# Last output projection in three column passes, each third of the second group normed and stored under the next; pooled rows moved into layer 3

### What is the reference?

```python
D_MODEL, D_INNER, DEPTH, CHUNK, EPS = 1024, 2048, 4, 64, 1e-6   # D, E = D_MODEL, D_INNER
def rms_norm(x, g):
    xf = x.astype(jnp.float32)
    y = xf * lax.rsqrt(jnp.mean(xf * xf, axis=-1, keepdims=True) + EPS)
    return (y * g.astype(jnp.float32)).astype(x.dtype)

def run_trunk(x, c, ...):
    for i in range(DEPTH):                       # DEPTH = 4, mixer i % 4
        shift, scale, gate = ada_modulation(c, w_ada[i], b_ada[i])
        h = rms_norm(x, g_norm[i]) * (1.0 + scale) + shift
        ...
        else:                                    # i == 3: multi-scale pooling
            pv, z = jnp.split(jnp.einsum('bsd,de->bse', h, w_in_d), 2, axis=-1)
            ext, pool_new = with_history(pv, hist_d, POOL_HIST)      # the newest 15 rows of pv go out
            dlt = (multi_scale_pool(ext, pos0, s_len) - pv).reshape(bsz, s_len, POOL_GROUPS, POOL_GROUP_W)
            y = jnp.einsum('bsgc,gcf->bsgf', dlt, w_pool_d).reshape(bsz, s_len, D_INNER) * scale_pool_d
            out = jnp.einsum('bse,ed->bsd', y * jax.nn.silu(z), w_out_d)
        x = x + gate * out
    return rms_norm(x, g_final), v_rows, conv_b_new, conv_c_new, pool_new
```

### What does the change do?

`last_out` takes the place of the last output phase. It holds all eight weight tiles of the output projection and goes over the 1,056 columns in three passes of 352, so that 24 units of 16 matmuls (one PSUM bank each) stand where eight units of 48 stood; the first six units begin with 12 of their 16 contraction blocks. Residual, square and sums of squares follow each unit at 352 columns. The sums of a third are made by four matmuls of 88 columns into four bands of 32 partitions, so that add and reciprocal run over 128x88; a masked multiplication spreads the result to 128x352, the root is taken there, and one matmul with `sel` over 128 partitions broadcasts it into bank 6, from which `apply` reads it. The root of a third stands behind unit 8q+10, its broadcast behind unit 8q+13. `apply` works on 352 columns; two channel blocks go out in one store, and the sample rows of all eight in one. The final norm of group 0 keeps its order, its hooks now behind every third unit. The pooled rows are made in the input phase of layer 3, group 1, behind channel pairs 2 and 4, in banks 6 and 7, and so their eight weight tiles stand earlier in the ring's order.

```diff
--- before.py
+++ after.py
@@ -489,11 +489,7 @@
             else:
                 s.op("dve", lambda h: h.scalar_tensor_tensor(out=x[:, d, c0:c0 + n], in0=x[:, d, c0:c0 + n], scalar=gfT[:, d:d + 1], in1=rb,
                                                              op0=ALU.mult, op1=ALU.mult), reads=rk + ["x%d.%d" % (g, d), "cst1"], writes=["x%d.%d" % (g, d)])
-                if g == 0:
-                    s.dma("sp", "oy%d" % (d % 4), yp[d][:, 0:NPA], x[:, d, XTRA + HALO:XCOL[0]], reads=["x0.%d" % d], writes=["O.y0%d" % d])
-                else:
-                    s.dma("sp", "oy%d" % (d % 4), yp[d][:, NPA:2 * NPA], x[:, d, 0:NPA], reads=["x1.%d" % d], writes=["O.y1%d" % d])
-                    s.dma("sp", "oz%d" % (d % 4), ysm[d], x[:, d, NPA:NPA + 32], reads=["x1.%d" % d], writes=["O.z%d" % d])
+                s.dma("sp", "oy%d" % (d % 4), yp[d][:, 0:NPA], x[:, d, XTRA + HALO:XCOL[0]], reads=["x0.%d" % d], writes=["O.y0%d" % d])
         return sq, stats, rstd, bc, apply, scale, modulate
 
 
@@ -597,6 +593,110 @@
             for fn in hooks.get(d, ()):
                 fn()
 
+
+    def last_out(hooks, late):
+
+        gate = modv(3)
+        eorder = [e for e in range(16) if e not in late] + list(late)
+        W = NCOL[1] // 3
+        Q = W // 4
+        x = xt[1]
+        ws = [get(("out3", d, 1)) for d in range(8)]
+        ws = [(v3(w, 16), k) for w, k in ws]
+        bank = {}
+        for fn in hooks.get(-1, ()):
+            fn()
+
+        def unit(q, d, lo=0, hi=16):
+            u = 8 * q + d
+            if u not in bank:
+                bank[u] = 3 * next_slot() if u % 3 == 0 else bank[u - 1] + 1
+
+            def f(h):
+                ins = None
+                for i in range(lo, hi):
+                    e = eorder[i]
+                    ins = h.matmul(PSB[:, bank[u], 0:W], lhsT=ws[d][0][:, e, :], rhs=ysT[:, e, q * W:(q + 1) * W], start=(i == 0), stop=(i == 15))
+                return ins
+            s.op("pe", f, reads=[ws[d][1]] + ["ys.%d" % eorder[i] for i in range(lo, hi)], writes=bk(bank[u]))
+
+        def residual(q, d):
+            u = 8 * q + d
+            xk = ["y1.%d.%d" % (q, d)]
+            for a, b, sq_ in ([(0, W, 0)] if q < 2 else [(0, W - 32, 0), (W - 32, W, 1)]):
+                xs = x[:, d, q * W + a:q * W + b]
+                s.op("dve", lambda h, xs=xs, a=a, b=b, sq_=sq_: h.scalar_tensor_tensor(
+                    out=xs, in0=PSB[:, bank[u], a:b], scalar=gate[:, 16 + d, sq_:sq_ + 1], in1=xs, op0=ALU.mult, op1=ALU.add),
+                    reads=["mod3.2", "x1.%d" % d], writes=bk(bank[u]) + xk + (["x1.%d" % d] if q == 0 else []))
+            o, ok = sq2(d)
+            s.op("act", lambda h: h.activation(out=o, in_=x[:, d, q * W:(q + 1) * W], func=AF.Square), reads=xk, writes=ok)
+
+        def sq2(d):
+            o = 2176 + 192 * d
+            return tb(o, W), tk(o, W // 2)
+
+        def stats(q, d):
+            o, ok = sq2(d)
+
+            def f(h):
+                ins = None
+                for r in range(4):
+                    ins = h.matmul(PSB[32 * r:32 * r + 32, 7, 0:Q], lhsT=onesD, rhs=o[:, r * Q:(r + 1) * Q],
+                                   start=(d == 0), stop=(d == 7), skip_group_check=True)
+                return ins
+            s.op("pe", f, reads=ok + ["onesD"], writes=bk(7))
+
+        sd, dk = tf(1600, Q), tk(1600, Q)
+        bd, bdk = tf(1728, W), tk(1728, W)
+        mk, mkk = tf(2112, 4), tk(2112, 4)
+        s.op("dve", lambda h: h.tensor_reduce(out=mk, in_=v3(ident, 4), axis=AX, op=ALU.add), reads=["ident"], writes=mkk)
+
+        def rstd():
+            s.op("dve", lambda h: h.tensor_scalar_add(out=sd, in0=PSB[:, 7, 0:Q], scalar1=EPS), writes=bk(7) + dk)
+            s.op("dve", lambda h: h.reciprocal(out=sd, in_=sd), reads=dk, writes=dk)
+            s.op("dve", lambda h: h.tensor_tensor(out=v3(bd, 4), in0=bass.AP(sd.tensor, sd.offset, [list(sd.ap[0]), [0, 4], [1, Q]]),
+                                                  in1=bass.AP(mk.tensor, mk.offset, [list(mk.ap[0]), [1, 4], [0, Q]]), op=ALU.mult),
+                 reads=dk + mkk, writes=bdk)
+            s.op("act", lambda h: h.activation(out=bd, in_=bd, func=AF.Sqrt), reads=bdk, writes=bdk)
+
+        def bc():
+            s.op("pe", lambda h: h.matmul(PSB[:, 6, 0:W], lhsT=sel, rhs=bd, start=True, stop=True), reads=bdk + ["sel"], writes=bk(6))
+
+        def apply(q, d):
+            xs = x[:, d, q * W:(q + 1) * W]
+            xk = ["y1.%d.%d" % (q, d)]
+            s.op("dve", lambda h: h.scalar_tensor_tensor(out=xs, in0=xs, scalar=gfT[:, d:d + 1], in1=PSB[:, 6, 0:W], op0=ALU.mult, op1=ALU.mult),
+                 reads=xk + ["cst1"], writes=xk + bk(6))
+            n = W if q < 2 else W - 32
+            if d % 2 == 1:
+                s.dma(("sp", "act")[(d // 2) % 2] if q == 2 else "sp", "oy%d_%d" % (q, d // 2), yp[d - 1:d + 1, :, NPA + q * W:NPA + q * W + n].rearrange("d p n -> p d n"),
+                      x[:, d - 1:d + 1, q * W:q * W + n], reads=["y1.%d.%d" % (q, d - 1), "y1.%d.%d" % (q, d)], writes=["O.y1%d%d" % (q, d // 2)])
+            if q == 2 and d == 7:
+                s.dma("sp", "oz", ysm.rearrange("d p n -> p d n"), x[:, :, NPA:NPA + 32], reads=["y1.2.%d" % i for i in range(8)], writes=["O.z"])
+
+        todo = {}
+        for q in range(3):
+            for d in range(8):
+                todo.setdefault(8 * q + d + 3, []).append(lambda q=q, d=d: stats(q, d))
+            todo[8 * q + 10].append(rstd)
+            todo.setdefault(8 * q + 13, []).append(bc)
+            for d in range(8):
+                todo.setdefault(8 * q + 13 + d // 2, []).append(lambda q=q, d=d: apply(q, d))
+        for d in range(6):
+            unit(0, d, 0, 12)
+        for u in range(24):
+            q, d = u // 8, u % 8
+            unit(q, d, 12 if u < 6 else 0)
+            residual(q, d)
+            for fn in todo.pop(u, ()):
+                fn()
+            if u % 3 == 2:
+                k = u // 3
+                for fn in hooks.get(k + (k > 2), ()) if k != 2 else list(hooks[2]) + list(hooks[3]):
+                    fn()
+        for u in sorted(todo):
+            for fn in todo[u]:
+                fn()
 
     GV, VN, JK, GBC, WR, LB, RBB, RBS = 0, 3072, 4096, 4608, 7680, 8192, 8448, 9472
     L0_AT = 2560
@@ -1337,25 +1437,25 @@
             s.op("dve", lambda h, dl=dl, c=c: h.scalar_tensor_tensor(out=ysT[:, c, 0:NC], in0=dl, scalar=prmT[:, c, 6:7], in1=ysT[:, c, 0:NC],
                                                                       op0=ALU.mult, op1=ALU.mult), reads=["cst1", "ys.%d" % c] + dk, writes=["ys.%d" % c])
 
-    def pooled_rows():
-
-        o, ok = tf(2048, 512), tk(2048, 512)
-        for p in range(2):
-            specs = [("in3", 4 * p + q) for q in range(4)]
-            tiles = [get(sp) for sp in specs]
-
-            def f(h, p=p, tiles=tiles):
-                ins = None
-                for kc in range(8):
-                    for q in range(4):
-                        ins = h.matmul(PSB[32 * q:32 * q + 32, p, 0:256], lhsT=sc32[:, kc, :], rhs=v3(tiles[q][0], 8)[:, kc, :],
-                                       start=(kc == 0), stop=(kc == 7), skip_group_check=True)
-                return ins
-            s.op("pe", f, reads=[k for _, k in tiles] + ["sc32"], writes=bk(p))
-            for sp in specs:
-                release(sp)
-            s.op("act", lambda h, p=p: h.activation(out=o[:, 256 * p:256 * p + 256], in_=PSB[:, p, 0:256], func=AF.Copy), writes=bk(p) + ok)
-        s.dma("sp", "o_pd", pd_o, o, reads=ok, writes=["O.pd"])
+    def pooled_rows(p):
+
+        o, ok = tf(8512, 512), tk(8512, 512)
+        specs = [("in3", 4 * p + q) for q in range(4)]
+        tiles = [get(sp) for sp in specs]
+
+        def f(h):
+            ins = None
+            for kc in range(8):
+                for q in range(4):
+                    ins = h.matmul(PSB[32 * q:32 * q + 32, 6 + p, 0:256], lhsT=sc32[:, kc, :], rhs=v3(tiles[q][0], 8)[:, kc, :],
+                                   start=(kc == 0), stop=(kc == 7), skip_group_check=True)
+            return ins
+        s.op("pe", f, reads=[k for _, k in tiles] + ["sc32"], writes=bk(6 + p))
+        for sp in specs:
+            release(sp)
+        s.op("act", lambda h: h.activation(out=o[:, 256 * p:256 * p + 256], in_=PSB[:, 6 + p, 0:256], func=AF.Copy), writes=bk(6 + p) + ok)
+        if p == 1:
+            s.dma("sp", "o_pd", pd_o, o, reads=ok, writes=["O.pd"])
 
     def state_outputs(l):
         s.dma("sp", "o_p%d" % l, st_out[l][0], outP[l].rearrange("p a b -> p (a b)"), reads=["oP%d" % l], writes=["O.p%d" % l])
@@ -1420,7 +1520,8 @@
              (1, 0): {0: [load_wrep], 3: [(2, 2)]},
              (1, 1): {3: [(3, 0)]},
              (2, 0): {14: [(3, 1)]},
-             (2, 1): {14: [(3, 2)]}}
+             (2, 1): {14: [(3, 2)]},
+             (3, 1): {2: [lambda: pooled_rows(0)], 4: [lambda: pooled_rows(1)]}}
     SCR = {0: L0_AT, 1: 6528, 2: 8896}
 
```

(17 more changed lines are left out.)

### What did one profiled run look like?

How to read it: one execution, slowest core, us unless ns; L and a number is a source line. 1 busy time by engine, 2 the same in 40 slices (tenths; PEclk the granted TensorE clock), 3 DMA queues, 4 the chain that set the end, 5 groups by cost and what they waited for, 6 DMA issues and landing times.

```text
span 2196.5 us, 38718 instructions; the slowest of 8 cores (2178.1 to 2196.5 us)
## 1 busy us (share of the span) xinstructions
PE 2073.5 (94%) x15725; PEld 1295.2 (59%) x15725; DVE 1044.8 (48%) x1463; ACT 685.4 (31%) x891; POOL 316.9 (14%) x605
## 2 busy tenths in 40 slices
PE   3999999999999999999999998999998999999996
PEld 1645666456666666666666664556564556666663
DVE  3454240542555554555545232555332657747745
ACT  3264313543011121111121434532445532222341
POOL 1001101011001000001003441103441100000000
PEclk9999999999999999999999999999999999999998
DMA  9836848078346543346446986667886743433347
GB/s 208 155 102 103 138 72 136 14 132 138 57 74 104 89 77 68 60 73 110 77 80 122 201 180 142 114 108 150 173 185 128 137 103 68 77 69 68 78 68 208
DMA packets 94064, 244.02 MB, mean 111 GB/s; under 512 B 17088, under 2 KB 42048, under 8 KB 93632
## 3 DMA queue, kind: packets, MB, share of 16 engines
q0 software_dynamic: 54992, 188.11, 48.6%
q1 hardware_dynamic: 38896, 53.43, 9.2%
HBM read 344.92 MB, written 13.76 MB: 163 GB/s over the span
## 4 chain that ended last, share of the span: by engine, by line
PE 83%; DMA 8%; DVE 3%; SPq 2%; ACT 2%; issue 2%; POOL 0%; DVEq 0%; ACTq 0%; POOLq 0%
PE ps L505 74%; PE ps L750 4%; DMA ring<-w_ada 2%; SPq L162 2%; PE ps L1120 2%; DMA ysT<-tmp 2%; DMA w_fold<-ring 1%; DMA ring<-w_in_a 1%; PE ps L1004 1%; PE ps L395 1%; DMA ring<-w_in_c 1%; PE ps L451 0%; DMA xa_sb<-xa 0%; PE ps L877 0%; DMA tmp<-tmp 0%
## 5 line engine op out<-in xcount | busy, mean ns | idle before, releaser
L505 PE MATMUL ps<-hT,ring 128*128 128x352 bf16 (+1 forms) x8448 | 1300.4, 315 | 22.0 <-DMA ring<-w_in_a 6.0
L505 PEld LDWEIGHTS ps<-hT,ring 128*128 128x128 bf16 x8448 | 826.0, 98 | 490.1 <-issue 40.3
L505 PE MATMUL ps<-ysT,ring 128*128 128x352 bf16 (+1 forms) x3072 | 470.4, 313 | 12.8 <-DVE xb_sb L594 5.1
L505 PEld LDWEIGHTS ps<-ysT,ring 128*128 128x128 bf16 x3072 | 297.8, 97 | 185.0 <-issue 21.4
L162 POOL DMA_DIRECT2D tmp<-tmp x256 | 129.5, 555 | 116.9 <-PE ps L1148 71.1
L750 PE MATMUL ps<-ring,hT 128*128 128x512 bf16 x544 | 123.6, 385 | 3.5 <-DMA ring<-w_in_a 2.7
L1073 DVE TENSOR_TENSOR tmp<-tmp,ps 128x1074 bf16<-128x1074 f32 (+3 forms) x64 | 45.5, 711 | 167.6 <-PE ps L505 160.9
L940 ACT ACTIVATE tmp<-ps 128x1074 f32<-128x1074 f32 (+1 forms) x32 | 33.9, 1059 | 263.7 <-PE ps L505 263.7
L951 DVE TENSOR_TENSOR tmp<-tmp,ps 128x1074 f32<-128x1074 f32 (+3 forms) x64 | 45.4, 709 | 140.4 <-PE ps L505 129.4
L1128 ACT ACTIVATE tmp<-ps,cst_sb 128x16 bf16<-128x16 f32 (+2 forms) x160 | 69.8, 437 | 111.4 <-PE ps L1120 87.8
L588 DVE SCALAR_TENSOR_TENSOR xb_sb<-ps,modT,xb_sb 128x1056 f32<-128x1056 f32 x32 | 42.2, 1317 | 119.6 <-PE ps L505 119.2
(11 more groups left out here) (182 smaller groups left out, 1619.9 us busy)
## 6 DMA issues: line engine op xcount, KB each, us to landing
ring<-w_in_b POOLq DMA_DIRECT2D x64, 512.0 KB, 5.3
ring<-w_ada POOLq DMA_DIRECT2D x48, 512.0 KB, 11.9
ring<-w_in_a POOLq DMA_DIRECT2D x48, 512.0 KB, 12.7
ring<-w_in_c POOLq DMA_DIRECT2D x48, 512.0 KB, 5.8
ring<-w_in_d POOLq DMA_DIRECT2D x24, 512.0 KB, 5.3
tmp<-tmp SPq DMA_DIRECT2D x128, 69.4 KB, 5.4
tmp<-tmp POOLq DMA_DIRECT2D x128, 69.4 KB, 5.7
tmp<-tmp SPq DMA_DIRECT2D x128, 67.5 KB, 5.0
```

The lines of the kernel that those rows point to most:

```text
L505: ins = h.matmul(PSB[:, 3 * sl + n, 0:W], lhsT=lw, rhs=rh[:, n * W:(n + 1) * W], start=(first and k == 0), stop=(last and k == len(pairs) ...
```

### What were the times without the change?

| | us |
|---|---|
| median of three runs | 2197.24 |
| lowest and highest run | 2192.96 and 2240.93 |
| the profiled execution's own time | 2198.0 |
| its span, slowest core (core 0) | 2196.5 |
| spans of the eight cores | 2178.1 to 2196.5 |
| TensorE (PE) busy in the span | 2073.5 (94%) |
| VectorE (DVE) busy | 1044.8 (48%) |
| ScalarE (ACT) busy | 685.4 (31%) |
| granted TensorE clock, mean of core 0 | 0.982 of full |

### Did it help?

Change in run time: -0.45%.

| | before | after |
|---|---|---|
| median of 20 runs, us | 2200.66 | 2189.33 |
| lowest, us | 2192.23 | 2180.52 |
| span of the profiled execution, slowest core | 2196.5 | 2186.3 (core 1) |
| TensorE busy | 2073.5 | 2071.9 (95%) |
| VectorE / ScalarE busy | 1044.8 / 685.4 | 1050.9 / 689.2 |

In some of the 20 executions of either kernel one die or both ran at a lower granted clock and took up to 2541.8 us; the ratio leaves these out. It is 0.9955, with a 95% interval from 0.9934 to 0.9976: 9.9 us faster, between 5 and 15. That is faster beyond the noise and far under 2%.

The account below looks back on a forecast made before the run. TensorE was taken to set the pace until the last output tile, then a serial tail; 14 us off the tail less 7 us added to the stream gives 7 us off 2196.5: 2190 us, 2181 to 2199 in 8 of 10 cases.

Parts of the forecast that it names:

- a tail shorter by 14 us: After the last output matmul: the serial tail of 28.0 us becomes 14 us, as everything in it works on a third.
- 7 us more in TensorE's stream: Before the last output matmul: pooled rows, small matmuls, broadcasts and insertions, less a wait that goes, add about 7 us net.
- The terms of the new tail: After the last output matmul: residual, square and sums 1.8 us, norm to broadcast 3.2, eight scalings 4.1, last stores 5.
- The step that was wrong: Last stores in the tail: 5 us, as five issues in place of sixteen; the pooled rows only a cost under the stream.
- the move of the pooled rows: From tail to layer 3's stream: 3.4 us, 64 matmuls at a lowered clock in the tail, now cost about 2 us.
- five issues in place of sixteen: End of the tail: the last stores take five issues where sixteen stood, and 5 us.
- The price in the stream: TensorE's work before the tail: about 7 us added net, the wait on the residual already taken off.
- The sums, put at 4.5 with their insertions: Output phase: 96 small matmuls with weight loads, 4 us, 3 of them under the stream; some twenty insertions, 1.5 us more.
- The two further broadcasts: Output phase on TensorE: two more fp32 broadcasts cost 1.5 us.
- the wait of 1.1 us on the residual: Output phase: this wait of 1.1 us goes, as a bank is now free long before its next unit.
- The feared lateness: Output phase: resident or earlier pooled tiles late, or TensorE held 5 us at each third's broadcast: 2203 us; no separate chance.

### Why was the prediction right?

The forecast was 2190 us (2181 to 2199), 7 us less, from a tail shorter by 14 us and 7 us more in TensorE's stream; the median measured is 2189.33. From the start of the last group in layer 3 to the end, the kernel takes 194.5 us where it took 201.3, so 6.8 less, on every core within 1.5 us; the timed runs have 9.9 less with 5 to 15 as the interval, and nothing before layer 3 was changed.

**The main cause is the shorter tail behind the last output matmul: 14.7 us in place of 28.1.** With the pooled rows already moved in both, going by thirds, with the stores that belong to them, takes it from 24.9 to 14.7 us. In the kernel before, 4.33 MB were to be stored after that matmul, at some 390 GB/s, beginning only when a norm over 1,056 columns was through; after it the last third's 1.44 MB come behind a norm and eight scalings of a third, and the 1.09 MB that are left of the second third's stores run under that norm. The first store of what comes last goes out 8.1 us after the last output matmul in place of 11.4, and the end follows it by 6.65 us in place of 13.5. Two things bind there one above the other. With a third of the bytes stored and all the scaling kept (pooled rows moved, no thirds), the tail went from 24.9 to only 22.6 us, and stood then on the scalings of 9.9 us. So storing less alone would not have done; the column order also takes two thirds of the scaling out of the tail. Scaling less alone was not tried.

**The terms of the new tail were right in sum and off in parts, and that the parts cancel to 0.6 us is luck.** Residual, square and sums were put at 1.8 us and took 2.9, as VectorE had four scalings of the second third (2.0 us) in its queue before the sums. The norm up to its broadcast was put at 3.2 and took 4.0: the product that spreads the reciprocal over 352 columns costs 0.5, and the broadcast took 1.51 us. TensorE had stood idle for 3.3 us before it, and its granted clock in it was 0.50 (1.2 GHz); the same broadcast inside the stream, at 1.00 (2.4 GHz), took 0.75. The scalings took 4.0 where 4.1 was said, and the end came 3.8 behind them where 5 was said for the last stores.

**The step that was wrong is what the stores cost, and with it what the pooled rows did in the tail.** The prediction gave the move of the pooled rows a price of 2 us in layer 3 and no gain in the tail. In fact, in the kernel before, their store stood at the head of SyncE's queue and waited for 64 small matmuls and a copy, and the output stores waited behind it: the first one went out at 14.5 us instead of 11.4. With the move alone the tail shrank by 3.2 us, which more than pays the 2.2 us in layer 3: 1.05 us faster. The prediction also spoke of five issues in place of sixteen. Five stores without thirds made the tail 1.2 us longer, since the first had to wait for two scalings and the bytes stayed; sixteen stores with thirds, all from SyncE, made it 2.1 us longer. So the number of stores matters only when few bytes are left, and whether it is then the number or the one queue is open. The tail's 13.4 us are thus, taken in this order, 3.2 from the move and 10.2 from the thirds with their stores; the forecast had the sum because it took the old tail whole, from the trace.

**The move is worth far more with thirds than alone.** Eight resident tiles fill the ring, and with the pooled rows left in the tail their weights loaded only in the last third, beside stores, the last in 21.5 us where 5.4 is the median: 207.3 us, 6 slower than the kernel before. Thirds without the move lose 6.0 us, the move alone gains 1.05, both together gain 6.8.

**The price in the stream was right in size.** It was put at 7 us and is 6.6: 2.2 for the pooled rows (2 said) and 4.4 for the output stage (5 said). The sums, put at 4.5 with their insertions, cost about 4.8 us: 20 of the 24 groups stand before the last wide matmul, 16 of them alone at 0.25 us each. (The prediction took 3 of its 4 us for small matmuls to lie under the stream; 20 of 24 would have been 3.3.) The two further broadcasts cost 1.2 where 1.5 was said. Against that the wait of 1.1 us on the residual is gone, as forecast, and about 0.5 more comes back, most of it because the wide matmuls followed each other at a mean of 150.3 ns in the kernel before and at 149.3 where the sums stand in batches. So 4.8 and 1.2 less 1.6 are the 4.4.

The cost of the sums lies mostly in the breaks: with the same 96 small matmuls issued in three batches the output stage gave 3.5 us back, and 191.0 us stood where 194.5 had. The rows point to the change of shape as what makes the break. The sums use 32 columns of the array and the units all 128; a group directly beside an fp32 broadcast, which uses all 128 like the units, still cost 0.25 us, and the one group that stood directly beside other matmuls of 32 columns cost 0.04, which gives an estimate of 0.21 us for a change there and back and 0.01 for a small matmul. The Trainium skill, "TensorEngine Tiling (Array Packing)", section "Key Properties", states that a change of the tiling mode drains TensorE. The trace agrees, at the estimated 0.21 us for there and back, though no run here tells a drain from another cost of the change, and the group of 0.04 us is a single place in the program, alike on all eight cores.

**The feared lateness did not come.** It was priced at 2203 us, with weights late or 5 us lost at each third's broadcast (which its own numbers do not give: three times 5 on top of 2190 is 2205, and twice, for the two broadcasts under the stream, 2200). In the output stage after the change TensorE was busy for the whole 65.8 us: a broadcast comes three units behind its root, 7.9 us, and the root's chain took 2.3.

### What carries over to other kernels?

Where a kernel ends in scale-and-store, count three things from the last matmul: when the first store can go out and what stands before it in its queue, the bytes left over the rate, and the work on the engine that feeds them; going by columns shrinks all three, fewer and larger stores, of the same bytes, shrink none and delay the first. Put small matmuls of another shape between wide ones in batches (or, as one place here suggests, beside others of their own shape), not one group behind each unit. Before tiles are kept resident in a ring, look at what else must still pass through that ring, and move it ahead.

### What did the runs show of the hardware?

The issue of a store took longer in a long row of stores. With the pooled rows alone moved, the instruction for 128x1,024 columns took 0.33 us as the first, 0.40 as the second, and from the fourth on mostly 0.7 to 0.9, with the DMA engines at 0.9 busy. Busy engines alone do not do it: with four stores of two such blocks (1 MB) and one small one in their place, at the same 0.9, each issue took 0.37 to 0.47 us on every core. With a third of the bytes all eight took 0.33 us. The end of the first two kernels followed the bytes (13.7 and 13.3 us from first store to end) and not the issues. So a long row of issues at the end of a trace can be a sign of stores waiting ahead and not the cause of the end.

Twelve small matmuls of 88 columns in a row took 0.30 us by the trace, four took 0.22 us, and 32 took 0.53 (ends of matmuls are modelled): eight times as many for two and a half times the time.

The Trainium skill, "DMA: Bandwidth & Descriptors", section "Bandwidth", has as its rule to batch transfers to 1 MiB or more for 75% of the peak; its figures are for single loads issued from GpSimd. Here the stores ran at some 390 GB/s at 512 KB each already and at no more in pairs of 1 MB, and the pairs lost 1.2 us by starting later, so the measurement decides against pairing for this tail. The same page, section "Anatomy of one DMA", gives a fixed cost of about 2.0 us for one transfer on the GpSimd path; the stores of 16 KB, issued by SyncE, landed in 1.8 us (median) where the engines were not full, which is close to it.
